# A Hymba-style decoder layer on eight cores: the residual stream with features on partitions, norms without transposes, roots spread over partitions by TensorE

### What is the reference?

```python
def rms_norm(x, gain):
    y = x * lax.rsqrt(jnp.mean(x * x, axis=-1, keepdims=True) + 1e-5)
    return y * gain

h = x + 0.5 * swiglu(rms_norm(x, g_ffn1), w_ffn1_in, w_ffn1_out)
u = rms_norm(h, g_mix)
q, k, v, B, C, xc = split(u @ w_mix_in)          # 512 + 128 + 128 + 3 * 512 columns
attn = sliding_window_attention(rope(q), rope(k), v, sinks)   # window 128, 8 heads on 2
conv = B * causal_depthwise_conv3(C * xc)
h = h + concat(rms_norm(attn, g_attn_out), rms_norm(conv, g_conv_out)) @ w_mix_out
h = h + cross_attention(rms_norm(h, g_xattn), rms_norm(mem, g_mem))  # 256 memory tokens, 4 heads
h = h + 0.5 * swiglu(rms_norm(h, g_ffn2), w_ffn2_in, w_ffn2_out)
return rms_norm(h, g_final)
```

### What was edited?

The residual stream (input, `h1`, `h2`, output, and the tiles `hF` and `hM`) lies with features on partitions; the host transposes input and output. A norm now works on pairs of 128-feature rows by 512 tokens (`q` is the pair, `s` the 512-token half of a job):

- ScalarE squares a pair into bf16, without a row sum. TensorE sums over the features: for each of four 128-token blocks and each of the two rows a matmul with the squares as weights and one column of ones; VectorE adds the sums of the four pairs; GpSimd makes the root, with tokens on partitions.
- For most norms GpSimd splits the root in two bf16 halves, and TensorE spreads it over the partitions (`spread`): eight 128x128 matmuls with a broadcast half as weights and the identity as moving operand. ScalarE copies the result to `rsF` or `rsM`, and VectorE writes `uF` or `uM` directly, input times gain (a column) times root. No transposes are left.
- The roots of a residual state are kept in 16 small tiles: squares are taken right after the residual is written (or, for input tiles, early in another job), and scaling comes later, after a second load.
- The norm ahead of the cross-attention isn't scaled: ScalarE casts `hM` to bf16, the gain goes into the combined key matrix, and the root into the exponential's scale.
- The roots of the two mixer norms go through DRAM (`store_root`, `load_root`: 4-byte elements out, a broadcast row in), VectorE scales `mixT`, and the mixer's output is one chain of eight matmuls for each 128 features, evicted by one addition; before it was two chains of four, each evicted with its root.
- All matmuls that write the residual now have the weights matrix as weights operand and 512 tokens as moving operand. The first group of job 0 holds four column pairs, not three, and the halves of the mixer start at listed slots and not every 90.

```diff
+    def sums(nk, sq, ss, root):
+        for q in range(parts(nk)):
+            put(sq[q], "sq", nk, q)
+            put(ss[q], "ss", nk, q)
+        put(root, "root", nk)
+    def scaled(ck, slots):
+        for q, k in enumerate(slots):
+            put(k, "xn", ck, q)
...
+                ck = ("FN", j + 1, s)
+                if ck != ("FN", 7, 1):
+                    put(u0 - 14, "bc", ck)
+                    for q in range(4):
+                        i = 4 * s + q
+                        put(u0 - 5 + i if i < 2 else xn[i - 2] + 1, "xload", ck, q)
+                    scaled(ck, xn[4 * s:4 * s + 4])
...
     if H:
-        for q in range(2):
-            for i in range(2):
-                put(2 * q - 6, "sq", ("N1", H, q), i)
-            put(2 * q - 6, "newton", ("N1", H, q))
-            for i in range(2):
-                put(2 * q - 4, "xn", ("N1", H, q), i)
-                put(2 * q - 3, "T", ("N1", H, q), i)
+        put(-14, "bc", ("N1", H))
+        for q in range(4):
+            put(((-9, -8, -5, -4) if H == 4 else (-14, -13, -8, -6))[q], "xload", ("N1", H), q)
+            put(((-6, -5, -2, -1) if H == 4 else (-9, -7, -5, -3))[q], "xn", ("N1", H), q)
     else:
...
     put(43, "newtonM", H, 1)
+    put(44, "bst", ("M", H, 1))
+    put(46, "bld", ("M", H, 1))
     put(49, "newtonM", H, 0)
-    for m in range(8):
-        put(43 + m * 3 // 4, "mo", H, 1, m // 4, m % 4)
-        put(49 + m * 3 // 4, "mo", H, 0, m % 2, m // 2)
-    put(43, "gM", (H, "xat"))
+    put(50, "bst", ("M", H, 0))
+    put(52, "bld", ("M", H, 0))
+    for part in range(2):
+        for i in range(2):
+            put((55 if part == 0 else 49) + i, "mscale", H, part, i)
+    for d in range(8):
+        put(57 + d, "mo", H, d)
     if H < 7:
         put(44, "cs", H + 1)
-    for q in range(2):
-        for i in range(2):
-            put(53 + 2 * q, "sq", ("N2", H, q), i)
-        put(53 + 2 * q, "newton", ("N2", H, q))
-        for i in range(2):
-            put(55 + 2 * q, "xn", ("N2", H, q), i)
-            put(57 + 2 * q, "T", ("N2", H, q), i)
-    if H < 7:
-        put(61, "gM", (H + 1, "mix"))
+    sums0 = lambda nk, sq, ss, root: sums(nk, [base + k for k in sq], [base + k for k in ss], base + root)
+    sums0(("N2", H), [59, 61, 63, 65], [61, 63, 65, 67], 67)
+    for q in range(4):
+        put(59 + 2 * q, "cast", H, q)
     for i in range(8):
-        put(60 + i * 3 // 2, "XS", H, i)
-        put(61 + i * 3 // 2, "XP", H, i)
-        put(62 + i * 3 // 2, "XR", H, i)
+        put(68 + i * 3 // 2, "XS", H, i)
+        put(69 + i * 3 // 2, "XP", H, i)
...
+        def chain_of_u(out, pairs, ready, *names):
+            for i, (a, b) in enumerate(pairs):
+                for x in seen.need((*ready, i // 2)):
+                    e.wait_ge(*x)
+                m = e.matmul(out, lhsT=a, rhs=b, start=i == 0, stop=i == len(pairs) - 1)
+            m.then_inc(*pe_full.tick(*names))
...
+                fh, n, s, d = c, s, unit[4], unit[5]
+                wv = [tile(tF, (j, "out", fh, n, p), 4 if p < 2 else 3, 512) for p in range(3)]
+                b = open_bank(unit, "f")
+                for x in seen.need(("act", j, fh * FH + FH - 1, s)):
+                    e.wait_ge(*x)
+                r0 = (d % 4) * 128
+                chain(ps[:, b, :], [(wv[f // 4][:, f % 4, r0:r0 + 128], act[:, f, s * 512:(s + 1) * 512]) for f in range(FH)],
                       ("bank", unit), *[("tileread", (j, "out", fh, n, p)) for p in range(3)],
-                      *([("actfree", j, fh)] if n == 1 else []))
...
-        def transposes(nk, i):
-            key = ("T", nk, i)
+                      *([("actfree", j, fh, s)] if n == 1 else []))
+        def sums_of(nk, q):
+            key = ("ss", nk, q)
             b = open_bank(key, "x")
-            t = xn[r_xn.take((nk, i))]
-            for s in seen.need(("xn", nk, i), ("consts",)):
-                e.wait_ge(*s)
-            for kc in range(KC):
-                m = e.transpose(psb(b)[:, kc * 128:(kc + 1) * 128], t[:, kc * 128:(kc + 1) * 128], identb)
-            m.then_inc(*pe_full.tick(("bank", key), ("xnread", nk, i)))
+            t = sq_dst(nk, q)
+            for s in seen.need(("sq", nk, q), ("ones",)):
+                e.wait_ge(*s)
+            n = t.shape[1]
+            for blk in range(blocks(nk)):
+                for i in range(n):
+                    m = e.matmul(ps[:, b, blk:blk + 1], lhsT=t[:, i, blk * 128:(blk + 1) * 128], rhs=ones[:, 0:1],
+                                 start=i == 0, stop=i == n - 1)
+            m.then_inc(*pe_full.tick(("bank", key), ("sqread", nk, q)))
+        def spread(ck):
+            key, nk = ("bc", ck), root_of(ck)
+            b = open_bank(key, "x")
+            t = smb[r_sm.of(nk)]
+            for s in seen.need(("halves", nk), ("consts",)):
+                e.wait_ge(*s)
+            for blk in range(blocks(nk)):
+                for i in range(2):
+                    m = e.matmul(ps[:, b, blk * 128:(blk + 1) * 128], lhsT=t[:, i, blk:blk + 1].to_broadcast([128, 128]), rhs=identb,
+                                 start=i == 0, stop=i == 1)
+            m.then_inc(*pe_full.tick(("bank", key), ("smfree", nk)))
         def kx_unit(m):
             wv = tile(tM, ("xk", m // 2), KC, 256)
             b = open_bank(("kx", m), "w")
-            for s in seen.need(("u", ("MEM",), 1)):
+            for s in seen.need(("u", ("MEM",), 1), ("u", ("MEM",), 0)):
...
+        def mo_unit(H, d):
+            n, r0 = d // 4, (d % 4) * 128
+            wv = [tile(tM, (H, "mo", part, n), 4, 512) for part in (1, 0)]
+            key = ("mo", H, d)
+            b = open_bank(key, "m")
+            for i, part in enumerate((1, 0)):
+                for kc in range(4):
+                    for s in seen.need(("mw", H, part, kc // 2)):
+                        e.wait_ge(*s)
+                    m = e.matmul(ps[:, b, :], lhsT=wv[i][:, kc, r0:r0 + 128], rhs=mixT[:, part * 4 + kc, :],
+                                 start=i == 0 and kc == 0, stop=i == 1 and kc == 3)
+            m.then_inc(*pe_full.tick(("bank", key), ("tileread", (H, "mo", 1, n)), ("tileread", (H, "mo", 0, n)), ("mixfree", H, "mo")))
...
+            r0 = (d % 2) * 128
+            chain(ps[:, b, :], [(wv[:, kc, r0:r0 + 128], mixT[:, kc, :]) for kc in range(KC)],
+                  ("bank", key), ("tileread", (H, "vo", d // 2)), ("mixfree", H, "xo"))
...
+        def square(nk, q):
+            r_sq.take((nk, q))
+            if in_ring(nk):
+                r_xs.of((nk, q))
+            prev = r_sq.prev((nk, q))
+            src, ready = sq_src(nk, q)
+            for s in seen.need(*ready, ("sqread", *prev) if prev is not None else None):
+                e.wait_ge(*s)
+            e.activation(out=sq_dst(nk, q)[:, :, :], in_=src, func=AF.Square).then_inc(
+                *act_norm.tick(("sq", nk, q), *([("xread", nk, q)] if nk[0] == "X" and nk[1] else [])))
+        def spread_out(ck):
+            key = ("bc", ck)
+            name, dst = rs_place(ck)
+            r_rs[name].take(ck)
+            prev = r_rs[name].prev(ck)
+            for s in seen.need(("bank", key), ("rsread", prev) if prev is not None else None):
+                e.wait_ge(*s)
+            e.copy(out=dst, in_=ps[:, B.of(key), 0:128 * blocks(ck)]).then_inc(*act_out.tick(("free", key), ("rs", ck)))
+        def cast(H, q):
+            for s in seen.need(("hMw", H, 2 * q), ("hMw", H, 2 * q + 1), ("uMfree", H, "conv")):
+                e.wait_ge(*s)
+            e.copy(out=pair(uM, q, 0), in_=pair(hM, q, 0)).then_inc(*act_norm.tick(("cast", H, q)))
         def evict(key, dst, src, *names):
             for s in seen.need(("bank", key)):
@@ -1014,30 +1081,28 @@
                 e.wait_ge(*s)
...
+        def sums_of(nk, q):
+            key = ("ss", nk, q)
+            t, n = sm[r_sm.take(nk)], blocks(nk)
+            prev = r_sm.prev(nk)
+            for s in seen.need(("bank", key), ("ssum", nk, q - 1) if q else ("smfree", prev) if prev is not None else None):
+                e.wait_ge(*s)
+            src = ps[:, B.of(key), 0:n]
+            if q == 0:
+                m = e.tensor_copy(out=t[:, 0, 0:n], in_=src)
+            else:
+                m = e.tensor_tensor(out=t[:, 0, 0:n], in0=t[:, 0, 0:n], in1=src, op=ALU.add)
+            m.then_inc(*dve_norm.tick(("free", key), ("ssum", nk, q)))
+        def scale(ck, q):
+            src, ready = xn_src(ck, q)
+            dst, over = xn_dst(ck, q)
+            name, rs = rs_place(ck)
+            n = src.shape[1]
+            for s in seen.need(*ready, *over, ("rs", ck), ("gcol",)):
+                e.wait_ge(*s)
+            for i in range(n):
+                g = gain_of(ck) + n * q + i
+                m = e.scalar_tensor_tensor(out=dst[:, i, :], in0=src[:, i, :], scalar=gcol[:, g:g + 1], in1=rs, op0=ALU.mult, op1=ALU.mult)
+                m.then_inc(*dve_norm.tick(*([("u", ck, q), ("xread", ck, q), ("rsread", ck)] if i == n - 1 else [])))
```

(159 more changed lines are left out.)

596 lines of the change are left out of this document (250 added, 346 removed).

### What did one profiled run look like?

How to read it: one execution, slowest core, us unless ns; L and a number is a source line. 1 busy time by engine, 2 the same in 40 slices (tenths; PEclk the granted TensorE clock), 3 DMA queues, 4 the chain that set the end, 5 groups by cost and what they waited for, 6 DMA issues and landing times.

```text
span 2821.1 us, 45494 instructions; the slowest of 8 cores (2795.4 to 2821.1 us)
## 1 busy us (share of the span) xinstructions
PE 2664.1 (94%) x15326; PEld 1365.9 (48%) x15326; DVE 1551.3 (55%) x2942; ACT 874.9 (31%) x1996; POOL 364.8 (13%) x677
## 2 busy tenths in 40 slices
PE   5999899989999999899979999999999989999997
PEld 2545444554455445544544455445544544464443
DVE  3543466547654765466537654665476546654434
ACT  3213433323331334222424332333133422243111
POOL 2101100111111111101111111111111110111000
PEclk9999999999999999999999999999999999999999
DMA  8768594565757546845567547575755694645653
GB/s 189 127 131 145 154 203 97 113 151 114 185 152 170 96 109 179 211 77 120 124 154 164 142 120 163 119 193 134 166 94 121 148 246 69 120 116 107 166 91 85
DMA packets 118387, 392.57 MB, mean 139 GB/s; under 512 B 13712, under 2 KB 19472, under 8 KB 118160
## 3 DMA queue, kind: packets, MB, share of 16 engines
q0 software_dynamic: 68288, 235.14, 47.0%
q1 hardware_dynamic: 49872, 154.50, 15.9%
HBM read 535.45 MB, written 55.71 MB: 210 GB/s over the span
## 4 chain that ended last, share of the span: by engine, by line
PE 82%; DMA 8%; DVE 4%; issue 3%; ACT 2%; POOL 0%; DVEq 0%; SPq 0%; ACTq 0%; POOLq 0%
PE ps L653 78%; DMA h<-hM 3%; DVE xn L1190 2%; DMA xst<-h 1%; PE ps L696 1%; DMA hM<-h 1%; DMA wt<-w_ffn_in 1%; DMA xst<-x 1%; DVE hF L1199 1%; PE ps L811 1%; ACT junk L989 1%; PE ps L848 1%; PE ps L837 1%; PE ps L825 1%; PE ps L739 0%
## 5 line engine op out<-in xcount | busy, mean ns | idle before, releaser
L653 PE MATMUL ps<-uF,wt 128*128 128x512 bf16 x5632 | 1286.0, 381 | 7.2 <-DMA wt<-w_ffn_in 6.3
L653 PEld LDWEIGHTS ps<-uF,wt 128*128 128x128 bf16 x5632 | 548.6, 98 | 646.4 <-issue 28.9
L653 PE MATMUL ps<-wt,act 128*128 128x512 bf16 x2816 | 638.2, 382 | 0.5 <-DVE sg L1162 0.5
L968 ACT ACTIVATE sg<-ps 128x512 f32<-128x512 f32 (+1 forms) x374 | 216.4, 579 | 914.2 <-PE ps L653 825.2
L653 PEld LDWEIGHTS ps<-wt,act 128*128 128x128 bf16 x2816 | 275.6, 99 | 325.8 <-issue 12.9
L1162 DVE SCALAR_TENSOR_TENSOR sg<-sg,ps 128x512 f32<-128x512 f32 (+1 forms) x374 | 247.0, 660 | 262.6 <-ACT sg L968 261.6
L1177 DVE SCALAR_TENSOR_TENSOR hF<-ps,hF 128x512 f32<-128x512 f32 x256 | 176.8, 691 | 343.9 <-PE ps L653 327.2
L1170 DVE TENSOR_TENSOR act<-sg,ps 128x512 bf16<-128x512 f32 x352 | 242.0, 688 | 129.3 <-PE ps L653 113.0
L653 PE MATMUL ps<-uM,wt 128*128 128x512 bf16 x1088 | 257.3, 379 | 16.6 <-DVE mx L1468 12.8
L653 PE MATMUL ps<-wt,mixT 128*128 128x256 bf16 (+1 forms) x1536 | 244.1, 308 | 3.6 <-ACT uF L1002 2.9
L1542 POOL DMA_DIRECT2D wt<-w_ffn_in x176 | 96.0, 549 | 727.4 <-PE ps L653 530.0
(11 more groups left out here) (167 smaller groups left out, 2043.2 us busy)
## 6 DMA issues: line engine op xcount, KB each, us to landing
wt<-w_ffn_in POOLq DMA_DIRECT2D x176, 512.0 KB, 8.0
wt<-w_ffn_out POOLq DMA_DIRECT2D x64, 512.0 KB, 6.1
hF<-x SPq DMA_DIRECT2D x32, 512.0 KB, 16.1
wt<-w_cx POOLq DMA_DIRECT2D x32, 512.0 KB, 7.3
h<-hF SPq DMA_DIRECT2D x32, 512.0 KB, 7.1
hM<-h SPq DMA_DIRECT2D x32, 512.0 KB, 9.6
wt<-w_mo POOLq DMA_DIRECT2D x32, 512.0 KB, 6.7
wt<-kq POOLq DMA_DIRECT2D x32, 512.0 KB, 4.7
```

The source lines that it names most:

```text
L653: m = e.matmul(out, lhsT=a, rhs=b, start=i == 0, stop=i == len(pairs) - 1)
L968: e.activation(out=t[:, 0:n], in_=ps[:, B.of(unit), 0:n], func=AF.Tanh, scale=0.5).then_inc(*act_gate.tick(("sg", unit)))
```

### How fast was the old version?

| | |
|---|---|
| median of three runs (lowest, highest) | 2830.51 us (2829.1, 2855.51) |
| span of the profiled execution, slowest core | 2821.1 us (eight cores 2795.4 to 2821.1) |
| TensorE matmuls busy | 2664.1 us, 94% |
| TensorE weight loads busy | 1365.9 us, 48% |
| VectorE busy | 1551.3 us, 55% |
| ScalarE busy | 874.9 us, 31% |
| GpSimd busy | 364.8 us, 13% |
| DMA | 392.57 MB, mean 139 GB/s |
| mean granted TensorE clock, slowest core | 0.984 |

### What was predicted before the run?

It took TensorE, busy for 94% of the span, as the bound. 2830.5 - 149 removed + 98 added on TensorE + 25 of new waits made about 2805, less some 15 for shorter waits: 2790 us, 2745 to 2850 in 8 cases of 10.

### What happened to the run time?

New time over old: 1.0835, so slower.

The changed kernel takes 3071.33 us (median of four runs, 3065.26 to 3137.14), the kernel before 2829.81 us in the same comparison: a ratio of 1.0835, 95% interval 1.0772 to 1.0898, some 240 us slower.

The account below looks back on a forecast made before the run.

Parts of the forecast that it names:

- strongest way to the other side: Mixer's roots through DRAM queue behind the residual's loads; output matmuls wait 12 us in each half, ending at about 2870 us.
- two DMAs in a row: Mixer's roots, stored to DRAM and loaded back between slots 49 and 55: some 10 us.
- 2 to 3 us of stall in each of eight halves: Allowance for waiting on the mixer's roots from DRAM, 20 us in all.
- The transposes' 84.2 us: TensorE time of the 1056 transposes, counted as removed.
- The spreads: Added on TensorE: some 32 spreads of eight 128-column matmuls, at 0.08 us a matmul, 21 us.
- the cross-attention's output: On TensorE, from 1024 matmuls of 256 columns to 512 of 512 columns: no change in time.
- The sums: Added on TensorE: forty norms of 32 one-column matmuls, about 1280 at 0.06 us, 77 us.
- grow by 14 us: TensorE's busy time, with sums and spreads added and the transposes removed, was to rise by 14 us.
- the wait for the transposes: TensorE's idle time at the transposes' wait for xn: 65 of the 79 us behind the start-up counted as won.
- the prediction's new waits: Stalls at the mixer's roots, 20 us, plus small VectorE additions and the longer last norm, 5 us.

### Why was the prediction wrong?

The prediction was 2790 us, within 2745 to 2850, most likely faster; the kernel came out at 3071.33 us, 240 us slower than before. As the strongest way to the other side it had named that the mixer's roots, on their way through DRAM and back, queue behind the residual's loads, and that the mixer's output matmuls wait 12 us in each half, which it priced at about 2870 us. The round trip is what happened, at more than twice that price, but by another mechanism: the store is slow for its small pieces and not for its place in the queue, and only 66 us of TensorE's waiting stood at the mixer's output; 86 and 55 us stood at the FFN's chains, whose banks VectorE had not read.

**The main cause.** The roots of the two mixer norms are stored to DRAM and loaded back as a broadcast row, one after the other, sixteen times in all. The store writes 512 pieces of 4 bytes. It landed after 25.8 us (median) and the load after 9.5 us; both pairs of one half together took 54 us in the half from 798 us on, where the schedule has about 12 slots from the first root to its last use (six of these slots took 13 us with the spread roots, from 775.90 to 788.95 us). VectorE waited 221.2 us for them in its program order, and TensorE waited 223 us for VectorE, at places where it waits 12 us with the roots spread. With the same roots spread over the partitions by TensorE and copied out by ScalarE, and the rest as it was, the kernel took 2818.85 us: 252 us less than the changed kernel and 0.3% less than the kernel before. So the loss is this round trip, and the rest of the change is nearly even.

**Within the round trip it is the 4-byte pieces.** With each partition's four roots written as one piece of 16 bytes the store landed in 6.4 us and the kernel took 2862.63 us, 209 us less. With 512 pieces of 16 bytes it landed in 7.9 us and took 2872.64 us. So neither the number of pieces nor the store's place in the queue is the cause of its late landing; going from 16 to 4 bytes for a piece is. (Smaller pieces also put more of them side by side in one stretch of DRAM; no run separates the two.) The 4-byte pieces hold up other transfers too: on each core 96 to 207 DMA packets, nearly all of 2 to 4 KB, took over 4 us, against none in the kernel before and with the 128 pieces of 16 bytes. Even with fast stores the two DMAs in a row cost 44 us against the spread on chip (2862.63 against 2818.85 us). The Trainium skill, "DMA: Bandwidth & Descriptors", section "Rules for kernel authors", says that a last dimension that isn't contiguous becomes one descriptor per element and advises a contiguous one; the trace agrees: the changed kernel moved 170229 packets and the one with 16-byte pieces 164085, 6144 fewer, which is 384 for each of the 16 stores. But the count, 128 to 512 pieces with four times the bytes, cost only 1.5 us. The same page's "Specifications" puts the limit for full rate at 512 bytes, with a read-modify-write below; here pieces of 4 and of 16 bytes are both far below it and landed after 25.8 and 6.4 us, so the size still counts below that limit.

**The step that failed.** The prediction gave the mixer's roots two DMAs in a row, "some 10 us", and allowed "2 to 3 us of stall in each of eight halves, 20 us". The round trip was the right term to add, and it was mis-sized: the two DMAs took 35 us (25.8 + 9.5), VectorE waited about 28 us in each half, and the whole term was worth 252 us. The sum had taken the 7.1 to 9.6 us of 512 KB transfers as a measure for a store of 2 KB; the 4-byte elements were named and not priced. It also counted one pair, where SyncE, which issues in order and waits for each store, ran the second pair behind the first. Even with 16-byte pieces (6.4 + 7.9 us for a pair) the term would have been 44 us, twice what was allowed.

**A wait that was not foreseen.** The mixer's output became one chain of eight matmuls, so each 128 features need weight tiles of both parts, and the eight chains need four tiles of 4096 bytes per partition. The ring of mixer weights, which held 20512 bytes before, has 15072 after the change, three tiles, as the tiles for the spread roots (8192 bytes) and for the squares took more room than `xn` and the gain tile gave back. The fourth is requested only after the first four chains, and TensorE waited 47.2 us for it, eight times, 7.2 us at most. The prediction's sum has no term for it. Without the two tiles of the second 512 features (and with the weights of the first 512 used twice) the kernel with spread roots fell from 2818.85 to 2770.33 us.

**What was right.** The transposes' 84.2 us and their 104.2 us of waiting are gone. The spreads were priced at 21 us and took 21.7 us; the cross-attention's output was priced as unchanged and took 115.7 us with the spread roots, after 117.0 us. The sums were priced at 77 us, from a mixer sum at 0.06 us a matmul, and took 54.7 us for 1280, 0.043 us each, so TensorE's busy time, which was to grow by 14 us, didn't: with the spread roots it was 2660.3 us, against 2664.1 us before. The 0.06 us had been read from groups of four matmuls, the new ones come in groups of eight.

**Where the expected gain went.** Of the wait for the transposes, 65 us were counted as won, and the kernel was to be 40 us faster; with the spread roots it was 10 us faster (2818.85 against 2828.46 us). With the spread roots TensorE's idle time is 160.2 us (2820.5 - 2660.3), against 157.0 us before. In place of 104.2 us at the transposes it waits 40.7 us for the fourth tile, 27.2 us for GpSimd's halves ahead of a spread, 25.5 us for squares (nearly all in the first 60 us, where the kernel before had waits for xn too), 9.3 us for VectorE's addition of sums, and 12.3 us for `acth` and `uMh`, tiles of the halo tokens. So the prediction's new waits, 25 us in all, were too small even without the round trip. Taking out two of the mixer's weight tiles as well gives 2770.33 us, 58 us (2.1%) under the 2828.46 us of the kernel before in that comparison, more than was forecast. That kernel computes with other weights and loads 16 tiles less, so it shows the size of the wait and isn't a finished version. One with all four tiles in place wasn't tried, and the lighter waits weren't taken apart.

### What carries over to other kernels?

Price a small DMA by the size of its pieces, not by its bytes or by large neighbours: count the round trip (store, wait, load) against the slots it has, and add up those that one queue runs in order. If a few hundred values must be laid across partitions while engines wait in program order, a handful of small matmuls is the safer way: here 128 of them, 0.08 us each on an engine that was the bottleneck, bought back 252 us against the store in 4-byte pieces, and 44 us against the one in 16-byte pieces. When two chains are fused into one, count the operand tiles that must be present together and hold that against the ring's size, above all if the same change takes memory from the ring.

### What did the runs show of the hardware?

- A store of 2 KB from 128 partitions to DRAM in 512 pieces of 4 bytes lands after 25.8 us (14.0 to 28.2); in 128 pieces of 16 bytes after 6.4 us, in 512 pieces of 16 bytes (8 KB) after 7.9 us. These are medians of the core that ended last; over the eight cores they are 17.9 to 25.8, 5.1 to 6.4 and 5.9 to 7.9 us.
- The 4-byte and the 16-byte packets themselves are short (9 ns each in the median), but with the 4-byte store packets of other transfers stretch beside them. While the store of the changed kernel was under way (798.12 to 816.76 us) the DMA engines were busy for 0.98 of the time (the column ahead of the last) and moved 52 GB/s; during the store in 512 pieces of 16 bytes (786.40 to 794.76 us) they were as busy (1.04) and moved 148 GB/s. Over the whole span the packets of the weight queue took 48.2% of 3072.3 us, 1481 us, against 47.1% of 2879.1 us, 1356 us, for the same 235.14 MB. Packets of more than 4 us: 96 to 207 on each core with the 4-byte pieces, the longest 16.1 us; none with 128 pieces of 16 bytes, two on one core with 512. Why 4-byte pieces do this stays open.

```profile
798.12:816.76 18.64, 14.06 (x69) 6.02 (x68) 5.55 (x10) 3.48 (x7) 2.37 (x4) 0.99 0.98 52
```

```profile
786.40:794.76 8.36, 8.36 (x44) 3.58 (x43) 4.56 (x9) 2.29 (x5) 0.61 (x1) 1.00 1.04 148
```

- One-column matmuls with new weights each took TensorE 0.043 us (54.7 us for 1280), in groups of eight; in groups of four they took 0.06 us (7.7 us for 128).
- After a wait of 7.20 us in the changed kernel a chain of eight 512-column matmuls took 3.57 us instead of 1.89 us, with a granted clock of 0.50 in that stretch, the lower of the two levels (1.2 of 2.4 GHz), and of 0.97 between 880 and 900 us. The windows of that core, columns as named in the first line:

```profile
core 6: us, PE busy (x) PEld busy (x) DVE busy (x) ACT busy (x) POOL busy (x), PEclk, DMA share, GB/s
...
875.70:879.30 3.60, 3.57 (x14) 1.39 (x15) 0.00 (x0) 0.00 (x0) 0.00 (x0) 0.50 0.67 116
880.00:900.00 20.00, 19.89 (x118) 10.01 (x119) 6.45 (x14) 6.37 (x8) 2.81 (x5) 0.97 0.37 74
```
